# A two-layer streaming encoder on eight cores: pool tiles ahead of the convolution, traffic spread after full passes, squares of two norms added by VectorE

**Profile.** How to read it: one execution, slowest core, us unless ns; L and a number is a source line. 1 busy time by engine, 2 the same in 40 slices (tenths; PEclk the granted TensorE clock), 3 DMA queues, 4 the chain that set the end, 5 groups by cost and what they waited for, 6 DMA issues and landing times.

```text
span 2306.1 us, 42949 instructions; the slowest of 8 cores (2212.7 to 2306.1 us)
## 1 busy us (share of the span) xinstructions
PE 2072.2 (90%) x15304; PEld 1301.8 (56%) x15304; DVE 921.4 (40%) x1668; ACT 831.1 (36%) x1578; POOL 563.1 (24%) x972
## 2 busy tenths in 40 slices
PE   3879999998999999799999799999899957988897
PEld 1534444655444456556566456566566646867786
DVE  3643111755412156532156432178522323237522
ACT  3332111645211156521155521168412323238421
POOL 1251101417111113622023521113221133213220
PEclk9989999999999999999999999999999978999999
DMA  5545544643455354466575367535575766956694
GB/s 127 146 79 82 74 78 87 192 70 59 76 81 97 62 167 81 72 96 102 94 200 91 67 105 124 91 48 83 104 108 101 155 166 108 159 97 101 109 164 103
DMA packets 155268, 242.61 MB, mean 105 GB/s; under 512 B 57648, under 2 KB 76080, under 8 KB 152368
## 3 DMA queue, kind: packets, MB, share of 16 engines
q0 software_dynamic: 87312, 181.97, 48.6%
q1 hardware_dynamic: 66912, 56.45, 7.9%
q10 hardware_dynamic: 832, 1.37, 0.2%
HBM read 397.01 MB, written 11.01 MB: 177 GB/s over the span
## 4 chain that ended last, share of the span: by engine, by line
PE 67%; DVE 10%; DMA 7%; issue 6%; SPq 4%; ACT 3%; POOL 3%; DVEq 0%; ACTq 0%; POOLq 0%
PE ps L542 59%; DVE hn L1011 5%; PE ps L636 4%; DMA w<-ffn_w 3%; SPq L1400 2%; PE ps L570 2%; SPq L1361 1%; DMA av<-a 1%; PE ps L597 1%; DVE Eb L1105 1%; DMA par_sb<-par 1%; DMA cat<-cvb 1%; DMA pool_out_weights<-wc 1%; POOL ta L1238 1%; PE ps L679 1%
## 5 line engine op out<-in xcount | busy, mean ns | idle before, releaser
L542 PE MATMUL ps<-hn,w 128*128 128x384 bf16 (+2 forms) x7040 | 1196.1, 329 | 54.5 <-DVE hn L1011 25.4
L542 PEld LDWEIGHTS ps<-hn,w 128*128 128x128 bf16 x7040 | 687.7, 98 | 536.8 <-issue 100.1
L1203 POOL DMA_DIRECT2D w<-ffn_w x364 | 192.4, 530 | 1031.0 <-PE ps L542 907.8
L542 PE MATMUL ps<-h,w 128*128 128x384 bf16 (+2 forms) x2464 | 408.2, 328 | 15.0 <-DMA w<-ffn_w 14.3
L1088 DVE TENSOR_TENSOR h<-ps,tmp 128x384 bf16<-128x384 f32 (+2 forms) x308 | 171.2, 558 | 617.2 <-PE ps L542 586.0
L840 ACT ACTIVATE tmp<-ps 128x384 f32<-128x384 f32 (+2 forms) x308 | 150.2, 490 | 623.4 <-PE ps L542 621.7
L542 PEld LDWEIGHTS ps<-h,w 128*128 128x128 bf16 x2464 | 241.7, 98 | 178.7 <-issue 19.6
L756 ACT ACTIVATE sq<-hT 128x384 bf16<-128x384 f32 (+2 forms) x240 | 122.8, 528 | 496.1 <-DVE hT L1080 484.3
L1080 DVE TENSOR_TENSOR hT<-hT,ps 128x384 f32<-128x384 f32 (+2 forms) x224 | 119.9, 552 | 365.8 <-PE ps L542 307.8
L1011 DVE SCALAR_TENSOR_TENSOR hn<-hT,par_sb,rstd 128x384 bf16<-128x384 f32 (+2 forms) x256 | 174.7, 789 | 56.5 <-ACT rstd L751 56.5
L636 PE MATMUL ps<-cat,w 128*128 128x512 bf16 (+2 forms) x640 | 132.1, 363 | 62.6 <-DMA cat<-cvb 46.8
(11 more groups left out here) (137 smaller groups left out, 1441.0 us busy)
## 6 DMA issues: line engine op xcount, KB each, us to landing
w<-ffn_w POOLq DMA_DIRECT2D x308, 256.0 KB, 4.9
w<-ffn_w POOLq DMA_DIRECT2D x56, 704.0 KB, 8.4
w<-hg_in POOLq DMA_DIRECT2D x112, 256.0 KB, 7.4
cmat<-conv_matrices SPq DMA_DIRECT2D x16, 1152.0 KB, 17.6
w<-w_in POOLq DMA_DIRECT2D x60, 256.0 KB, 5.0
hT<-xt SPq DMA_DIRECT2D x14, 512.0 KB, 9.2
hT<-xt SPq DMA_DIRECT2D x16, 384.0 KB, 4.9
w<-w_out POOLq DMA_DIRECT2D x40, 128.0 KB, 3.8
```

The source lines that it names most:

```text
L542: ins = pe.matmul(out, lhs(k), rhs(k), start=k == 0, stop=k == nk - 1)
L1203: pool.dma_start(out=arr[:, i].rearrange("p k c -> p (k c)"), in_=src).then_inc(landed[i].h, landed[i].mark(*key, by=16))
```

**Starting point.**

| what | us |
|---|---|
| median of 3 runs (2309.89 to 2528.0) | 2310.15 |
| the profiled execution, its time | 2307.74 |
| its span on the slowest core, core 3 | 2306.1 |
| TensorE busy on that core | 2072.2 (90%) |
| VectorE, ScalarE, GpSimd busy | 921.4 (40%), 831.1 (36%), 563.1 (24%) |

**Reference program.**

```python
def conv_pool_mixer(h, ...):
    z = h @ w_in                                  # 512 values, 512 gates, 512 pool columns
    a = a_val * sigmoid(a_gate)
    a = causal_depthwise_conv(a, width=31) + dw_b
    a = silu(layernorm(a, ln_g, ln_b))
    # four groups of 128 pool columns, trailing means over 2, 4, 8, 16 frames
    d = means(ug) - ug
    p = einsum(d, pool_w) * pool_scale
    return concatenate([a, p]) @ w_out

h = x
h = h + conv_pool_mixer(rmsnorm(h, g0))
h = h + swiglu_ffn(rmsnorm(h, ...))
h = h + hgrn2_mixer(rmsnorm(h, g1))               # chunkwise recurrence, 8 heads
h = h + swiglu_ffn(rmsnorm(h, ...))
return rmsnorm(h, final_g)
```

**Change tried.** It has five parts.

1. *Order of X.* All twelve tiles of half 0 come before its convolution, with four of half 1 beside them. Tiles 4 and 5 of half 1 come after it, then `stat` 0, then tiles 6 to 9 of half 1 with the first three `lna` of half 0; the fourth after the first block of the second convolution; tile 10 ahead of `stat` 1 and tile 11 behind it; the first `lna` of half 1 before `out`, the other three after its first three steps. After a state pass, `ra` of heads 6 and 7 goes from behind tiles 3 and 4 to behind tiles 5 and 6, `rb` from 5 and 6 to 7 and 8. In pass 0 two matrices instead of four come before the first `hn`, and `wc` is spread between the tiles.
2. *Means.* `ta` and `tb` have two buffers each; GpSimd runs all four means of half 0, then loads four output weights, and so on. `pool_diff` goes to other places: (0,0) to (0,2) at three evictions of the first convolution, (0,3) at tile 8 of half 1, (1,0) and (1,1) at the last two evictions of the second convolution, (1,2) and (1,3) at `out` 1 and 4.
3. *Squares.* For the norm ahead of layer 1 in half 0 and for the final norm of both halves, VectorE adds up the eight squares (`add_square`), and TensorE does one matmul instead of eight (on an odd core nine norms: five of the first kind, four of the second).
4. *After a full pass* (on an odd core once, ahead of pass 4): `cmat` is loaded by ScalarE's queue (`mtx`: the first block after `dn` 5 of half 1, two after the first tile of X, one after the fifth, when `y` has left); the residual x is loaded by ScalarE's queue at the first two blocks of the convolution (`xres`); the second `y` is stored after three values instead of two.
5. *Start.* GpSimd and SP wait for all four first pieces of x before they load more weights and the second half's x. The two plans' branches are swapped in the program.

```diff
-        ta = sb("ta", [4, 132], F32, at=stage + 81728)
-        tb = sb("tb", [4, 132], F32, at=stage + 83840)
+        tas = [sb("ta%d" % i, [4, 132], F32, at=stage + 81728 + 4224 * i) for i in range(2)]
+        tbs = [sb("tb%d" % i, [4, 132], F32, at=stage + 83840 + 4224 * i) for i in range(2)]
...
-                        for g in range(4):
+                        for g in range(2):
...
-                        for i in range(10):
-                            over.setdefault(i, []).append(("mat", m, 4 + i))
+                        for i in range(12):
+                            over.setdefault(i, []).append(("mat", m, 2 + i))
                     elif after_state(m):
                         lag = 4
-                        over = {0: [("hn", m, "mix", 0, 1)], 1: [("sc", m - 1, 7)], 2: [("ex", m - 1, 7)], 3: [("ra", m - 1, 6)], 4: [("ra", m - 1, 7)],
-                                5: [("rb", m - 1, 6)], 6: [("rb", m - 1, 7)]}
+                        over = {0: [("hn", m, "mix", 0, 1)], 1: [("sc", m - 1, 7)], 2: [("ex", m - 1, 7)], 5: [("ra", m - 1, 6)], 6: [("ra", m - 1, 7)],
+                                7: [("rb", m - 1, 6)], 8: [("rb", m - 1, 7)]}
                     else:
                         lag = 4
-                        over = {0: [("nrm", m - 1, "fin", 0, 1)]}
+                        over = {0: [("mtx", m, 1), ("mtx", m, 2)], 1: [("nrm", m - 1, "fin", 0, 1)]}
                         for i in range(4):
                             over[2 + i] = [("hn", m - 1, "fin", 0, 1, 2 * i, 2 * i + 2)]
-                    for i in range(10):
+                        over[4].append(("mtx", m, 3))
+                    for i in range(12):
                         yield "in", m, 0, i
                         yield from over.get(i, ())
-                        if i >= lag:
+                        if lag <= i < lag + 4:
                             yield "in", m, 1, i - lag
-                    for i in range(10 - lag, 6):
-                        yield "in", m, 1, i
                     for jb in range(4):
                         yield "conv", m, 0, jb
                         if m == 0 and jb < 2:
                             yield "mat", m, 14 + jb
-                    yield "in", m, 1, 6
-                    yield "in", m, 1, 7
+                        if m and is_full(m - 1) and jb < 2:
+                            yield "xres", m, jb
+                    yield "in", m, 1, 4
+                    yield "in", m, 1, 5
                     yield "stat", m, 0
-                    if m == 0:
-                        for g in range(4):
-                            yield "wc", m, g
-                    for i in range(2):
-                        yield "in", m, 0, 10 + i
-                        yield "lna", m, 0, i
+                    for i in range(4):
+                        if m == 0:
+                            yield "wc", m, i
+                        yield "in", m, 1, 6 + i
+                        if i:
+                            yield "lna", m, 0, i - 1
                     for jb in range(4):
                         yield "conv", m, 1, jb
-                        if jb < 2:
-                            yield "lna", m, 0, 2 + jb
-                    yield "in", m, 1, 8
-                    yield "in", m, 1, 9
+                        if jb == 0:
+                            yield "lna", m, 0, 3
+                    yield "in", m, 1, 10
                     yield "stat", m, 1
-                    yield "in", m, 1, 10
                     yield "in", m, 1, 11
+                    yield "lna", m, 1, 0
                     yield from rest(m, 0)
...
-                        if 0 < mo < 5:
-                            yield "lna", m, 1, mo - 1
+                        if mo < 3:
+                            yield "lna", m, 1, mo + 1
...
+                    if l and m + 1 < NP and i == 8:
+                        yield "mtx", m + 1, 0
...
+            def summed(kind, l, s):
+
+                return kind == "fin" or (kind, l, s) == ("mix", 1, 0)
...
+                        if summed(nk, l, s):
+                            w.wait_ge(n_ac, m, nk, l, s, 7)
+                            ins = pe.matmul(ps[:, b, 0:n], onesb, sqs[s][:, 0:n], start=True, stop=True)
+                        for c in range(0 if summed(nk, l, s) else 8):
                             w.wait_ge(n_sqp if (nk, l) == ("mix", 0) and after_state(m) else n_sq, m, nk, l, s, c)
                             ins = pe.matmul(ps[:, b, 0:n], onesb, src[:, c, 0:n], start=c == 0, stop=c == 7)
...
+                    elif kind == "mtx":
+                        jb, = step
+                        if jb == 0:
+                            w.wait_ge(cm_out, 3)
+                        w.wait_ge(o_mm, m - 1, "ffn", 1, 1, 7 if jb else 5)
+                        if jb == 3:
+                            w.wait_ge(y_out[0], m - 1)
+                        matrix_load(act, m, jb, ca_in)
+                    elif kind == "xres":
+                        s, = step
+                        w.wait_ge(n_hn, m - 1, "fin", 0, s, 7)
+                        act.dma_start(out=hT[:, s, :, 0:n], in_=xt[:, :, col0(m, s):col0(m, s) + n]).then_inc(xr_in[s].h, xr_in[s].mark(m, by=16))
...
+                def add_square(m, nk, l, s, c):
+                    n = size(m)
+                    w.wait_ge(n_sq, m, nk, l, s, c)
+                    if c > 1:
+                        w.wait_ge(n_ac, m, nk, l, s, c - 1)
+                    before = acc[s][:, 0:n] if c > 1 else sqf[s][:, 0, 0:n]
+                    out = sqs[s][:, 0:n] if c == 7 else acc[s][:, 0:n]
+                    dve.tensor_tensor(out, before, sqf[s][:, c % 3, 0:n], ALU.add).then_inc(n_ac.h, n_ac.mark(m, nk, l, s, c))
...
-                        if (s, i) == (1, 9):
+                        if (s, i) == (1, 8):
...
-                        if s == 0 and jb % 2:
-                            pool_diff(m, 0, jb // 2)
-                        if (s, jb) == (1, 2):
-                            pool_diff(m, 0, 2)
+                        if s == 0 and jb != 2:
+                            pool_diff(m, 0, min(jb, 2))
+                        if s and jb > 1:
+                            pool_diff(m, 1, jb - 2)
...
+                        if kind == "dn" and mo > 1 and (l or s == 0):
+                            add_square(m, "fin" if l else "mix", 0 if l else 1, s, mo - 1)
+                        if kind == "out" and (l, s) == (0, 0) and mo in (1, 4):
+                            pool_diff(m, 1, 2 + mo // 4)
                     elif kind == "up":
                         l, s, j = step
...
+                    before = u - 2 if u > 8 else u - 1
...
-                            w.wait_ge(x_in[3], 0, 0, 3)
+                            for c in range(4):
+                                w.wait_ge(x_in[c], 0, 0, c)
...
-                    means(m, 0, 0)
-                    means(m, 0, 1)
-                    if m:
-                        for mo in range(4):
-                            w_out(m, 0, mo)
-                    means(m, 0, 2)
-                    means(m, 0, 3)
-                    if m == 0:
-                        for mo in range(4):
-                            w_out(m, 0, mo)
+                    for g in range(4):
+                        means(m, 0, g)
+                    for mo in range(4):
+                        w_out(m, 0, mo)
                     means(m, 1, 0)
+                    means(m, 1, 1)
                     w_out(m, 0, 4)
                     w_out(m, 0, 5)
-                    means(m, 1, 1)
+                    means(m, 1, 2)
                     w_out(m, 0, 6)
                     w_out(m, 0, 7)
-                    means(m, 1, 2)
                     means(m, 1, 3)
                     w_ffn(m, 0)
                     full = is_full(m)
@@ -1344,11 +1399,6 @@
                     w.wait_ge(n_hn, m, "fin", 0, s, 7)
                     sp.dma_start(out=y[:, :, ycol0(m, s):ycol0(m, s) + n], in_=yT[s][:, :, 0:n]).then_inc(y_out[s].h, y_out[s].mark(m, by=16))
 
-                def matrices(m):
-                    for jb in range(4):
-                        cs = slice(jb * 4 * NS * 128, (jb + 1) * 4 * NS * 128)
-                        sp.dma_start(out=cmat[:, 4 * jb:4 * jb + 4].rearrange("p g s a b -> p (g s a b)"), in_=cm_d[:, cs]).then_inc(cm_in[jb].h, cm_in[jb].mark(m, by=16))
-
                 def values(m, s, j):
...
+                    values(m, 0, 2)
                     if m and is_full(m - 1):
                         y_store(m - 1, 1)
-                        x_load(m, 1)
-                    for s, j in ((0, 2), (1, 0), (0, 3), (1, 1)):
+                    for s, j in ((1, 0), (0, 3), (1, 1), (1, 2), (1, 3)):
                         values(m, s, j)
-                    for j in (2, 3):
-                        values(m, 1, j)
                     if m == 0:
```

64 lines of the change are left out of this document (41 added, 23 removed).

**Effect.** Run time went down by 1.7%.

| | before | changed |
|---|---|---|
| time, median of 4 runs, us | 2310.0 (2308.0 to 2528.0) | 2269.9 (2268.1 to 2272.2) |
| ratio, with 95% interval | 1 | 0.983 (0.9815 to 0.984) |
| span of the slowest core in the profile | 2306.1 | 2266.9 |
| mean span of the four odd cores in the profile | 2300.2 | 2266.4 |

The kernel is 1.7% faster: 40 us, where 57 were forecast. Which odd core is the slowest changes from run to run, within some 10 us, so for small differences the mean of the four odd cores is the better measure.

A forecast was written before the change was run, and what follows sets the result against it. Odd cores' plan was taken to set the time, with TensorE waiting 62.6 us for cat and projection weights. Terms -7 - 2 - 14.8 - 8 - 8 - 16 + 1.5 = -54.3 from 2307.7 gave 2253 us; range 2232 to 2285.

The forecast's parts named there:

- bytes bind: Rival, chance 0.25: pass 4's stall is the same bytes wherever issued, giving -6, and the start gains nothing; 2270 us.
- The signs: Expected in the changed profile: TensorE's output-projection waits under 30 us, hn near 29, statistics-to-cat 18 to 19, short VectorE waits.
- Start, -7: First normalisation on the slowest core: two matrices fewer ahead, parameters earlier through thinner traffic; -7 us, bounds 0 and -11.
- Pass 0, -2: Pass 0's waits: about 3 us less at the last cat, 1 us more for weights; -2, from -6 to +5.
- The chain of passes 1 to 4: Second statistics through normalisation and Silus to the last cat matmul: shorter by 11.9 us in pass 1, 9.2 in pass 3.
- Pass 1, -14.8: Pass 1: kt transpose wait gone (-3.6, -1.7), shorter stretch from second statistics to last cat (-9.5); -14.8 us, ceiling -17.
- Passes 2 and 3, -8 each: Stretch before the last cat 9.2 us shorter, statistics 1.2 later; -8 us for each pass, bounds -12 and +2.
- The gate: ScalarE's Tanh of tile 6, now behind the statistics, 4 to 5 us later; statistics priced 1.2 later in passes 2, 3.
- gate rules: Rival, chance 0.10: ScalarE's late Tanh makes the last values late every pass, 14 us per pass; 2323 us, slower.
- Pass 4, -16: Pass 4: residual x moved and matrices earlier cut VectorE's av stall by 16 us; net -16, bounds -24 and -6.
- Squares, +1.5: Nine norms: 9.8 us of TensorE matmuls saved, but VectorE's last addition comes later; +1.5 us, bounds -9.8 and +6.
- squares do pay: Rival, chance 0.10: VectorE's additions keep up with the matmuls, so the 9.8 us are cashed; 2242 us.

The follow-up runs named there:

- experiment 5: Changed kernel with the two plans' branches put back in the old order, even cores' code first: 2277.3 us.
- experiment 11: Kernel before with only the two plans' branches swapped, odd cores' code first: 2299.2 us, ratio 0.996.
- experiment 3: Changed kernel with GpSimd and SP waiting only for the fourth first piece of x, as before, not all four: 2271.4 us.
- experiment 1: Changed kernel with GpSimd making means (1,0) and (1,1) ahead of the first four output weights in pass 0: 2268.4 us.
- experiment 6: Changed kernel with wc made ahead of pass 0's first convolution and sent by SP after the values (1,1): 2269.6 us.
- experiment 8: Changed kernel with one ta and one tb again, every mean waiting for the pool_diff before it: 2282.8 us.
- experiment 4: Changed kernel with tiles 6 and 7 of half 1 ahead of the first statistics in every pass, as before: 2266.0 us.
- experiment 2: Changed kernel with VectorE's adding of squares undone, TensorE doing eight matmuls in all nine norms again: 2268.2 us.
- experiment 7: Changed kernel with the traffic after a full pass undone (matrices and residual x on SP's queue, second y after two values): 2292.8 us.
- experiment 10: Kernel before with only the traffic part (matrices and residual x on ScalarE's queue, second y after three values): 2303.3 us, ratio 0.996.

**Why the prediction was right and wrong, by its own steps.**

*The sum.* Faster, and inside the range, but 40 us and not 57; so it is within 2%, where 0.60 had been given to more than that. On the mean of the odd cores, where the terms can be compared, it is 34 for 54: of the 20 that are missing 4 are in the start and pass 0, 3 each in passes 1 and 2, 5 in pass 4's stall and 7 in the two stretches with final norms, of which 3 to 4 are shown to be the squares'. The time fell on the rival "bytes bind" (2270), which is a coincidence: its mechanism was pass 4's bytes and a start that gains nothing.

*The signs.* TensorE's waits at `out` are under 30, and it waits 1.7 us on average at the nine norms: both as said. No wait of VectorE for a mean is left in passes 1 to 4, but one of 17.53 us in pass 0. `hn` starts at 17, not near 29. From the second statistics to the last `cat` it is 20.4, 18.9 and 19.1 us in passes 1 to 3, where 18 to 19 were said.

*Start, -7.* The size was wrong and so was the cause of its larger part. The 2.6 us for two matrices fewer hold (`hn` at 20.3 with the branches swapped alone, at 17.7 with the whole change). But the parameters land 11 us earlier on most odd cores because the odd cores' code now comes first in the program (experiments 5 and 11); the thinner traffic that the step rested on does nothing (experiment 3). The trace of before held the answer on a core that the step did not use: core 0, an even one, whose code came first there, had its parameters at 14.2 and the odd cores at 25 to 34.

```profile
14.22 0.17 DVE L941 TENSOR_TENSOR lb<-par_sb 128x8 f32<-128x8 f32 x1 [6.44 <-DMA par_sb<-par]
14.39 5.17 DVE L966 TENSOR_TENSOR cmat<-half,par_sb 128x1152 bf16<-128x1152 f32 x4
```

*Pass 0, -2.* This step failed worst: +10.9 by the table, in two places. The larger, +9.7, lies ahead of the first convolution, and the step had no term for it: TensorE is ready 16.2 us earlier and reaches that convolution only 6.5 earlier. With the branches swapped alone the stretch takes 42.2 us (experiment 11), 4.1 more than before; the other 5.6 come with the rest of the change, and on core 5 TensorE waits there for its weights, 1.42 and 3.35 us. Which part of the change makes them late was not tried. That the start's net gain at this point comes close to the forecast 7 is luck.

The smaller is the stretch behind it, +1.2 for -2. The step looked at the last wait for `cat` and priced the later `wc` at 1 us. What was not followed is who stands behind `wc`: GpSimd's first output weight, behind it mean (1,0), behind it VectorE's `pool_diff`, which had been moved ahead of an eviction; and in SP's queue every `cat` issue. The first of these issues comes at 115.8 us (mean of the odd cores), 109.7 before, in spite of the earlier start. What is queued behind this wait was followed for the later passes and not for the first, the only one that has it. That the round trip is what binds this stretch is shown by experiments 1 and 6.

*The chain of passes 1 to 4.* Its two halves, worked out from the same timelines (mean of the odd cores, what was priced in brackets):

```
                                      pass 1       pass 2      pass 3      pass 4
first convolution to the end of
the second statistics, before           31.5         26.1        26.7        22.2
changed                                 35.6         30.9        30.2        29.1
longer by                          4.1 (2.4)    4.8 (1.2)   3.5 (1.2)   6.9 (3.5)
from there to the last matmul that
waits for cat, before                   30.3         26.7        26.9        25.5
changed                                 20.4         18.9        19.1        18.3
shorter by                        9.9 (11.9)    7.8 (9.2)   7.8 (9.2)     7.2 (7)
```

The shortening is there and 1 to 2 us short of its price. What was priced too low by more is that the second statistics come later.

*Pass 1, -14.8.* Measured -11.9. The mechanism is right but for one reason given. Ahead of the first convolution it gains 5.6 (5.3 forecast), and no `kt` wait is left in this stretch. From the second statistics to the last `cat` it is 20.7 us on core 5 (534.29 to 554.94), against 30.5 before on core 3 and 18.6 forecast (its terms as listed add up to 18.4). The two rows:

```profile
534.29 3.20 PE L559 MATMUL ps<-hn,w 128*128 128x512 bf16 x8
...
554.94 5.71 PE L658 MATMUL ps<-cat,w 128*128 128x512 bf16 x13 [2.15 <-DMA cat<-cvb]
```

The term mis-sized is the chain, by 2 in this half and by 1.7 in the later statistics. In this half two of the four groups of Silus wait 0.5 to 0.6 us for a normalisation (line 1127), whose three longest take 1.03, 1.04 and 1.35 us where 0.69 is usual; why they are longer was not tried. The reason that fails is the single buffer: experiment 8 has one buffer and the short chain all the same. What it costs, 2 to 3.5 us per pass, lies ahead of the statistics. Of what the prediction named, the new places of the `pool_diff` are left as the reason; no run undoes them alone.

*Passes 2 and 3, -8 each.* Measured -5.0 and -8.2. The total of pass 3 fits by two errors that cancel. From the first convolution to the mark (from the same timelines, mean of odd cores) it falls by 4.5 us (57.7 to 53.2), not 8, and ahead of the convolution 3.7 are won that the step had not cashed. The later statistics are the term that failed, 4.8 and 3.5 us for 1.2. One tile more now stands ahead of them, which was counted in pass 1 and not here, some 1.3 us (16 of its matmuls take 2.76). The gate, priced at 1.2 us, costs more: experiment 4 gives 2.8 and 1.4 back. TensorE in pass 3:

```profile
1253.97 1.70 PE L619 MATMUL ps<-av,cmat 128*128 128x96 bf16 x36 [1.84 <-DMA av<-a]
...
1281.97 4.32 PE L658 MATMUL ps<-cat,w 128*128 128x384 bf16 x13 [2.22 <-DMA cat<-cvb]
```

The "gate rules" rival has its place and not its price.

*Pass 4, -16.* Measured -7.3, near the bound of "bytes bind", but made otherwise. From the pass's first matmul to its convolution the odd cores take 26.8 us instead of 38.2 (mean): the stall's term is -11.3, not -16. Behind the convolution the forecast's terms cancelled, and so do the measured ones (-0.3). The other +4.3 lie ahead of the pass's first matmul. With the squares undone (experiment 2) this stretch is back at 513.2 us (517.9 changed, 513.6 before), but in the changed kernel's trace alone it lies between 515.0 and 521.6 on the four odd cores, so how much of it belongs to the squares is open.

VectorE's waits for `av` ahead of the first evictions were three before too, the 20.14 us and behind it on core 3

```profile
1870.92 0.42 DVE L1027 SCALAR_TENSOR_TENSOR a<-tmp,ps 128x256 bf16<-128x256 f32 x1 [5.85 <-DMA av<-a]
...
1873.12 0.42 DVE L1027 SCALAR_TENSOR_TENSOR a<-tmp,ps 128x256 bf16<-128x256 f32 x1 [1.68 <-DMA av<-a]
```

and are now

```profile
1819.34 0.75 DVE L1081 SCALAR_TENSOR_TENSOR a<-tmp,ps 128x256 bf16<-128x256 f32 x2 [5.41 <-DMA av<-a]
...
1826.98 0.42 DVE L1081 SCALAR_TENSOR_TENSOR a<-tmp,ps 128x256 bf16<-128x256 f32 x1 [6.89 <-DMA av<-a]
...
1832.15 0.20 DVE L1094 COPY ah<-av 128x128 bf16<-128x128 bf16 x1 [4.64 <-DMA av<-a]
```

Each is under 8, as forecast (on core 1 one is 11.0), but their sum goes from 27.7 to 16.9 only, close to the 15 us of stall that the prediction had named as a sign of being wrong. Before, TensorE on core 3 waited for VectorE's product and for its copy into `av`:

```profile
1864.88 1.86 PE L542 MATMUL ps<-hn,w 128*128 128x256 bf16 x8 [7.68 <-DVE a L1027]
1871.70 5.97 PE L597 MATMUL ps<-av,cmat 128*128 128x64 bf16 x144 [4.95 <-DVE av L961]
```

Now, on core 5, it waits there for its weights, and the convolution follows without a wait:

```profile
1818.39 1.03 PE L559 MATMUL ps<-hn,w 128*128 128x256 bf16 x8 [2.21 <-DMA w<-w_in]
...
1826.96 1.86 PE L559 MATMUL ps<-hn,w 128*128 128x256 bf16 x8 [1.21 <-DMA w<-w_in]
1828.62 5.30 PE L619 MATMUL ps<-av,cmat 128*128 128x64 bf16 x144
```

The window from the pass's first tile to its convolution (behind the engines: TensorE's clock, the DMA engines' share, GB/s; the earlier trace rows):

```profile
1801.00:1829.00 28.00, 19.60 (x138) 14.51 (x137) 8.27 (x18) 8.63 (x16) 5.46 (x14) 0.78 1.06 326
```

28 x 0.326 = 9.1 MB, close to the 9.3 of the forecast, with the DMA engines full: what was left to load was sized rightly, and it binds this stretch still. The Trainium skill's "DMA: Bandwidth & Descriptors", section "Issuing engines are not separate DMA queues", says that DMAs run on the same 16 DMA engines whichever engine started them. This trace agrees, with one sum of 326 GB/s over all queues. No run here moved a transfer to another queue without moving its time, so the gain by queue and by time isn't told apart. Undone, the traffic's part costs 19 in pass 4 (experiment 7); alone it gives 5 (experiment 10). The difference lies in part behind the convolution. With the old order the moved traffic makes the second statistics 6.2 us later (28.4 us behind the first convolution instead of 22.2). In the new order they are late by 4.8 even without it (27.0, experiment 7), and it adds 2.1 (29.1): the two delays overlap. Which transfer causes the delay was not tried.

*Squares, +1.5.* Right in sign, too small: undoing them gives about 5 us on the odd mean (experiment 2), 4.0 at the end. In the stretch that holds the final norm of pass 3 its trace has 5.3 less (589.6), but six runs with the added squares lie between 591.7 and 594.7 there, so 2 to 5 of it can be theirs. TensorE at the first final norm of pass 3 and at the last norm of the program:

```profile
1793.79 0.32 PE L587 MATMUL ps<-sqs,onesb 128*128 128x384 bf16 x1 [1.75 <-DVE sqs L1039]
...
2253.36 0.27 PE L587 MATMUL ps<-sqs,onesb 128*128 128x256 bf16 x1 [3.06 <-DVE sqs L1039]
```

The 15.4 us of such waits in nine norms outweigh the 9.8 us of matmuls saved; "squares do pay" is out. The last one, 3.06 at the very end of the program, has nothing beside it.

**What to carry to other kernels.**

A moved instruction is to be followed through every queue of the engine that it will wait for, in each pass that differs (the first above all), until something that does not wait is reached; a stall taken away alone can show only the next wait with the same end, as experiment 1 did. An earlier start is worth what is left of it at the next place that waits for something else, here 6.5 of 16.2 us. Compare the cores of one run with each other before calling a late start luck: here a core of the other plan had the fast start all along. And parts of a change need not add: the traffic was worth 5 us of pass 4 alone and 19 beside the new order of X.

**What was not expected of the hardware.**

Which of two branches of the program comes first decides the start: cores whose code comes second have their parameters at about 25 us (single ones at 30 to 34), those whose code comes first at 14, and swapping the branches swaps the two groups (before: odd 25.8 on core 1, even 14.2 on core 0; after experiment 11: 25.4 on core 0, and core 3 builds its matrices at 14.3). SP's first two loads stand for it: on core 1 before, and on core 3 in experiment 11:

```profile
5.79 4.87 SPq L1365 DMA_DIRECT2D hT<-xt  x2
```

```profile
2.60 0.95 SPq L1365 DMA_DIRECT2D hT<-xt  x2
```

The first is issued 3 us later and takes four more. Why, no run here shows.
